# A seed copied into an accumulation bank, and later slots for the turned inverses, in the gate stage of an RWKV-7 and attention encoder layer

## Chip, cores and metric

The kernel runs as one program on 1 core of one Trainium2 chip. The metric is the device time of one execution in microseconds (us), as the median of several runs; lower is better. TensorE is called PE below, VectorE DVE, ScalarE ACT, GpSimd POOL, and SyncE, which issues the DMAs of this stage, SP.

## The reference, cut to what matters

One encoder layer is applied to two sequences, 1024 tokens and 256 tokens, which the kernel holds side by side as T = 1280 columns of a matrix `xT` with 1024 rows. All arithmetic is fp32. The layer has a recurrent branch (RWKV-7), an attention branch, gates that mix the two, and a feed-forward network:

```python
z = jnp.einsum('btd,dc->btc', x, w_in)
z_rw, q, k, v, gate_logits = jnp.split(z, _offsets(IN_SPLIT), axis=-1)
o_rw = _rwkv7_branch(z_rw, ...)
o_att = _attention_branch(q, k, v, q_norm, k_norm)
gates = jax.nn.sigmoid(gate_logits).reshape(B, T, N_BRANCH, D)
merged = (gates[:, :, 0] * jnp.einsum('btc,cd->btd', o_rw, w_proj_rwkv)
          + gates[:, :, 1] * jnp.einsum('btc,cd->btd', o_att, w_proj_attn))
mix = jnp.einsum('btd,de->bte', merged, w_out)
h = _layernorm(ALPHA * x + mix, ln1_g, ln1_b, LN_EPS)
ff = jnp.einsum('btf,fd->btd', jnp.square(jax.nn.relu(jnp.einsum('btd,df->btf', h, w_ff1))), w_ff2)
return _layernorm(ALPHA * h + ff, ln2_g, ln2_b, LN_EPS)
```

The change lies in the part that computes `gates` (14 of its 16 row blocks of 128; two are done in the stage before). The recurrence of the RWKV branch is computed in chunks of 64 tokens, and each chunk needs the inverse of small triangular matrices. Those inverses don't depend on the gates; the kernel computes them in the same stage, on another engine, while PE computes the gates.

## The kernel before

The program is a row of stages with a barrier of all engines between them: attention, scaled (the inputs of the recurrence), **gate**, state (the recurrence itself), merge, and tail (output projection and feed-forward). `gate_stage` begins at line 990.

**Gate products.** The 14 row blocks are taken in pairs, and each pair with each half of the columns is a *unit*: NU = 14 units, `n` = 0 to 13, with Q = 320 columns to a quarter. A unit computes a 2 by 2 block product with seven products instead of eight, each of 4 matmuls with 320 columns (`product`, L1176; the trace records 8 matmuls for it). The functions `p1`, `p2`, `s1` to `s4` and `t4` issue one product each, and `z1` to `z7` count them. Some products add onto a bank that holds an earlier one: `p1` writes bank `first(n)` (0 or 1 by turns), and `s2`, `s3` and `t4` add to it there; `s1` writes bank `B2` and `s4` adds to it; `p2` has bank `B1` to itself. Between the steps ACT copies the partial results out to SBUF (L1295, counters `e1` to `e7`), POOL adds pairs of them (`add00`, `add01`, `add11`, L1390), ACT applies the sigmoid (`sigmoid`, L1301, or straight from the bank at L1322), and SP stores the quarter to HBM (`gate_out`, L1115). The result (0,0) of a unit is `p1` + `p2`: ACT copies both out (`P1b`, `P2b`), POOL adds them (`add00`), ACT applies the sigmoid in the next unit's turn.

**Operand sums.** POOL also makes the sums of the operands that the seven products need: `tokens` (L1347) for the columns, once for each half, and `weight_sum` (L1377, L1347) for the weights, four to each pair of units.

**Inverses.** Three batches (`BATCH`: 3, 3 and 2 pairs of heads). Each is loaded from HBM, masked by DVE (L1445), turned by PE in transposes of 128 columns (kind `fwd`, L1157) with ACT copying them to `inv` (L1276), and inverted by DVE in one chain of 60 dependent operations (L1464 and L1466 by turns, 120 to 960 elements for each partition), which counts `inverted`. Then PE turns the result back (kind `back`, L1165), ACT copies it to `back` (L1282), makes a re-ordered copy `flip` for the second half of the pieces (`turn`, L1268), and SP stores it (L1100). A *piece* is 4 transposes in one bank; banks 6 and 7 are used by turns, so piece `at` waits on PE until ACT has copied piece `at` - 2.

**The order of the work** is written out by hand. After each product of PE comes a numbered slot (`pieces(s)`; unit `n` begins at slot 3 + 7 n, after its `p1`; then come `s4` and `t4` of the unit before, `s2`, `s1`, `p2`, `s3`), and the table `SLOTS` says which pieces are turned in which slot. ACT runs through the same slots in the same order. A piece whose inverse isn't ready therefore stops PE, and everything behind it. In this version the turning back of the batches begins at slots 34, 55 and 80, in every second slot, and batch 2 is turned forward in slots 50 to 53.

Of the kernel before, what the change touches and what calls it, by code (L numbers as in the profile page):

```python
# [56 lines left out]
def after(eng, sem, n):  # L57

    if n > 0:
        eng.wait_ge(sem, n)  # L60
# [929 lines left out]
def gate_stage(nc, hbm, xT, cst, glob, ring, ahead, pool, ub_ready, late):  # L990

    with Stage(nc, "rg") as st:
# [7 lines left out]
        Tx = st.sb("Tx", 128, 3, 4, Q)  # L1000
        more = st.sb("more", 128, 2 * Q)
        ps = st.psum()
# [6 lines left out]
        part = [pool[:, 2 * UCOLS + Q * i:2 * UCOLS + Q * i + Q] for i in range(9)] + \  # L1009
            [ring[:, 2, Q * i:Q * i + Q] for i in range(3)]  # L1010
        P1b, U3b, X3b, DRb = part[0:2], part[2:4], part[4:6], part[6:8]
        U2b, P5b, P2b = part[8:10], part[10], part[11]
        w_ready, ld_ready = st.sems("w0 w1"), st.sems("ld_ready0 ld_ready1")
# [3 lines left out]
        e1, e2, e3, e4, e5, e6, e7 = st.sems("e1 e2 e3 e4 e5 e6 e7")  # L1017
        g00, g01, g11, s00, s01, s11 = st.sems("g00 g01 g11 s00 s01 s11")
        s_done, t_done = st.sems("s_done t_done")
# [6 lines left out]
        SLOTS = {}  # L1026
        for b, first, n in ((0, 1, 2), (1, 3, 4), (2, 50, 4)):
            for i in range(n):
                SLOTS.setdefault(first + i, []).extend((b, "fwd", g) for g in range(8 // n * i, 8 // n * i + 8 // n))
        for b, first in ((0, 34), (1, 55), (2, 80)):  # L1030
            for i in range(8):
                SLOTS.setdefault(first + 2 * i, []).extend((b, "back", g) for g in (2 * i, 2 * i + 1))
        ORDER = [piece for s in sorted(SLOTS) for piece in SLOTS[s]]

# [41 lines left out]
        def bank(b):  # L1076
            return ps[:, b, 0:Q]
# [7 lines left out]
        def _(sp):  # L1085
# [26 lines left out]
            def gate_out(n, i, j, x, done):  # L1112
                at = H * (n % 2) + Q * j
                sp.wait_ge(done, n + 1)
                sp.dma_start(hbm["gates"][block_of(n, i)][:, at:at + Q], x[n % 2]).then_inc(  # L1115
                    gate_sent[n % 2] if n < NU - 1 else late.last_gate, 16)
# [6 lines left out]
            for n in range(1, NU + 1):  # L1123
# [5 lines left out]
                finished(n)  # L1129
                gate_out(n - 1, 0, 0, P1b, s00)  # L1130
                sp.wait_ge(z4, n)
# [16 lines left out]
        def _(pe):  # L1148
# [44 lines left out]
            def p2(n):  # L1193
                after(pe, e2, n)
                product(bank(B1), weights_of(n // 2, 0, 1), corner(n % 2, 1, 0), z2, True)

# [24 lines left out]
            def t4(n):  # L1221
                tokens_ready(n, 4)
                pe.wait_ge(e7, n + 1)
                product(first(n), weights_of(n // 2, 1, 1), tsum(n, 4), z4, False)

            pe.wait_ge(ahead[2], 16)
            for j, (t0, n) in enumerate(SPANS):
# [32 lines left out]
        def _(act):  # L1260
# [48 lines left out]
            for n in range(NU + 1):  # L1309
                s = 3 + 7 * n  # L1310
                if n < NU:
                    after(act, gate_sent[n % 2], 64 * (n // 2))
                    copy(n, P1b[n % 2], first(n), z1, e1)
                if n:
                    sigmoid(n - 1, P1b, g00, s00)
                pieces(s)
# [19 lines left out]
                if n < NU:  # L1336
                    pieces(s + 4)
                    after(act, g00, n)
                    copy(n, P2b, bank(B1), z2, e2)
                    pieces(s + 5)  # L1340
                    copy(n, U3b[n % 2], first(n), z7, e7)
                    pieces(s + 6)

        @block.gpsimd
        def _(gp):
# [45 lines left out]

            def add00(n):
                add(n, P1b[n % 2], P2b, e2, e1, g00)

            def add11(n):
# [15 lines left out]
            tokens(1, 2)  # L1411
            add00(0)
            tokens(1, 3)
# [4 lines left out]
            for n in range(1, NU + 1):  # L1418
# [13 lines left out]
                if sums:  # L1432
                    for s in (2, 3, 4):
                        weight_sum(p, s)
                if n < NU:
                    add00(n)

# [1474 lines left out]
```

## Time and profile before

| | us |
|---|---|
| runs shown | 3261.92, 3267.58, 3259.46; median 3261.92 |
| the profiled execution's own time | 3262.58 |
| its span in the profile | 3260.4 |
| PE busy | 3132.7 (96%) |
| DVE busy | 1919.9 (59%) |
| ACT busy | 1055.9 (32%) |
| POOL busy | 387.1 (12%) |

The profile shows one execution. Times are in us from its start, durations of single instructions in us in a timeline and in ns in a group. A number in square brackets behind a row is the idle time of the engine just before it, with the line that ended it. "x8" is a count of instructions that the view has merged. Matmuls overlap, so the pace of PE is read from start to start and not from the durations.

### The profile page before, as it was taken

To read this page: it belongs to the slowest core of one execution; us is meant where nothing else is said; L and a number is where in the kernel's file an instruction comes from. 1 tells how busy PE (TensorE), PEld (TensorE's weight loads), DVE (VectorE), ACT (ScalarE), POOL (GpSimd) and SP (SyncE) were. 2 spreads that over 40 slices of the span, in tenths; PEclk is the share of its full clock that TensorE was granted. 3 is DMA by queue.
4 is the path that set the end of the run, shared out by engine and by line. 5 is a ranking of instruction groups with operands and counts; after the bars stand their busy time and mean duration, and the time that the engine had idled before them with its cause. 6 is when DMAs were issued, how large, how long until landed. Compare 5 with 4: busy or idle time off the path is not lost. (4 is left out here: it accounts for less than half of the span.)

```text
span 3260.4 us, 61273 instructions
## 1 busy us (share of the span) xinstructions
PE 3132.7 (96%) x26248; PEld 2098.7 (64%) x26248; DVE 1919.9 (59%) x3037; ACT 1055.9 (32%) x1731; POOL 387.1 (12%) x250
## 2 busy tenths in 40 slices
PE   9999999999999988989999999999999999999997
PEld 4565665545555556777787777667666666666665
DVE  2337762667776699546566565645555456545446
ACT  2327662334333225533443441003311111221111
POOL 0000000000000363300000233324200000300002
PEclk9999999999999999999999999999999999999998
DMA  3222101334453512455565423312122122122121
GB/s 142 58 55 53 46 32 51 118 125 141 153 173 123 209 65 90 160 180 163 165 173 153 173 92 126 140 65 72 59 65 79 63 65 78 59 97 83 60 65 65
DMA packets 225979, 336.98 MB, mean 103 GB/s; under 512 B 56112, under 2 KB 184496, under 8 KB 218672
## 3 DMA queue, kind: packets, MB, share of 16 engines
q1 hardware_dynamic: 225712, 333.08, 31.6%
q8 instruction: 209, 3.42, 0.4%
q14 instruction: 58, 0.48, 0.0%
HBM read 230.13 MB, written 96.34 MB: 100 GB/s over the span
## 5 line engine op out<-in xcount | busy, mean ns | idle before, releaser
L656 PE MATMUL ra_ps<-xT,ring 128*128 128x512 f32 (+1 forms) x1152 | 429.8, 526 | 0.0
L2415 PE MATMUL tl_ps<-merged,pool 128*128 128x320 f32 x1440 | 405.7, 434 | 2.7 <-PEq L108 2.1
L2415 PEld LDWEIGHTS tl_ps<-merged,pool 128*128 128x128 f32 x1440 | 273.9, 191 | 119.2 <-issue 5.2
L656 PEld LDWEIGHTS ra_ps<-xT,ring 128*128 128x128 f32 x1152 | 214.3, 190 | 199.0 <-issue 189.3
L2678 DVE TENSOR_TENSOR oR<-tl_ps,oR 128x320 f32<-128x320 f32 x416 | 202.0, 489 | 151.2 <-PE tl_ps L2415 148.5
L2500 ACT ACTIVATE ring<-tl_ps 128x320 f32<-128x320 f32 x96 | 42.0, 437 | 533.8 <-PE tl_ps L2415 533.8
L2415 PE MATMUL tl_ps<-hold,pool 128*128 128x320 f32 x720 | 202.6, 432 | 0.0
L2684 DVE TENSOR_TENSOR merged<-tl_ps,ring 128x320 f32<-128x320 f32 x96 | 47.2, 491 | 255.5 <-PE tl_ps L2415 140.4
L2415 PE MATMUL tl_ps<-xT,pool 128*128 128x320 f32 x640 | 182.7, 432 | 0.0
L2415 PEld LDWEIGHTS tl_ps<-hold,pool 128*128 128x128 f32 x720 | 136.8, 190 | 57.0
L2415 PE MATMUL tl_ps<-merged,sums 128*128 128x320 f32 x544 | 160.7, 435 | 5.8 <-DVE oR L2676 3.2
L317 PE MATMUL at_ps<-xT,ring 128*128 128x512 f32 (+1 forms) x432 | 159.1, 521 | 0.0
L1586 PE MATMUL rc_ps<-pool 64*128 64x192 f32 x1280 | 151.3, 354 | 7.2 <-DVE rc_ps L1787 3.9
L2415 PEld LDWEIGHTS tl_ps<-xT,pool 128*128 128x128 f32 x640 | 121.6, 190 | 50.7
L1738 DVE TENSOR_TENSOR rc_SC<-rc_ps,cst 128x512 f32<-128x512 f32 x160 | 110.2, 689 | 71.9 <-PE rc_ps L1586 71.9
L342 PE MATMUL at_ps<-at_qk 128*128 128x512 f32 (+1 forms) x288 | 129.1, 585 | 8.8 <-ACT at_p L410 8.3
L2415 PEld LDWEIGHTS tl_ps<-merged,sums 128*128 128x128 f32 x544 | 102.0, 190 | 53.8 <-issue 12.9
L354 PE MATMUL at_ps<-at_turned,at_v 32*128 32x256 f32 x2176 | 129.5, 381 | 4.5 <-DVE at_ot L494 4.1
L354 PEld LDWEIGHTS at_ps<-at_turned,at_v 32*128 32x128 f32 x2176 | 111.3, 185 | 32.4 <-issue 26.4
L317 PEld LDWEIGHTS at_ps<-xT,ring 128*128 128x128 f32 x432 | 82.1, 190 | 72.6 <-issue 68.9
L471 DVE TENSOR_REDUCE at_mx<-at_ps 128x1 f32<-128x1024 f32 (+1 forms) x80 | 84.2, 1052 | 60.8 <-PE at_ps L342 60.7
L2415 PE MATMUL tl_ps<-hold,sums 128*128 128x320 f32 x432 | 119.2, 432 | 0.0
(334 smaller groups left out, 5454.7 us busy)
## 6 DMA issues: line engine op xcount, KB each, us to landing
pool<-ub SPq DMA_DIRECT2D x320, 160.0 KB, 2.8
ub<-ra_ub SPq DMA_DIRECT2D x32, 1280.0 KB, 5.4
pool<-in_w_ff SPq DMA_DIRECT2D x32, 1024.0 KB, 4.8
pool<-in_w_ff SPq DMA_DIRECT2D x64, 512.0 KB, 3.5
ring<-in_w_in SPq DMA_DIRECT2D x38, 512.0 KB, 3.7
pool<-in_w_merge SPq DMA_DIRECT2D x15, 1024.0 KB, 4.9
ub<-ra_v SPq DMA_DIRECT2D x16, 640.0 KB, 6.4
xT<-in_xT SPq DMA_DIRECT2D x15, 640.0 KB, 6.9
```

The costliest lines, as they stand in the source:

```text
L317: last = pe.matmul(ps[:, z_bank(i) + j, 0:n], w[:, i % 3, 128 * k:128 * k + 128], xT[:, k, t0:t0 + n], start=(k == 0), stop=(k == KT - 1))
L342: last = pe.matmul(ps[:, 2 * (t % 2) + b // 512, 0:n], qk[:, h, t0:t0 + 128], qk[:, QH + h // (QH // KVH), k0 + b:k0 + b + n], start=True, ...
L354: last = pe.matmul(ps[:, 4 + i, 0:256], values_of(g, i, j), pT[g % 2][32 * i:32 * i + 32, j].rearrange("p t q -> p (t q)"), start=(j == 0) ...
L471: dve.reduce_max(mx[:, c:c + 1], scores_of(t), AX.X).then_inc(mx_done, 1)
L656: last = pe.matmul(ps[:, bank + j, 0:n], w[c][:, 128 * i:128 * i + 128], xT[:, i, t0:t0 + n], start=(i == 0), stop=(i == KT - 1))
L1586: last = pe.matmul(ps[:, 4 + 2 * (q % 2) + h, 192 * j:192 * j + 192], x[rows, 2 * q + j, CH:3 * CH], x[rows, 2 * q + j, 3 * CH:6 * CH], st ...
L1738: dve.tensor_tensor(SC[g % 2][:, 2 * q:2 * q + 2, :, :], score_view(ps, q, 0, 2 * CH), cst[:, at:at + 128].unsqueeze(1).unsqueeze(1).broad ...
L2415: last = pe.matmul(bank(n, b), lhs(k), rhs(k), start=(fresh and k == 0), stop=(k == d - 1), skip_group_check=True)
L2500: act.activation(cp[n % 2][:, c, :], bank(n, b), ACT.Copy).then_inc(done, 1)
L2678: dve.tensor_tensor(y, bank(n, b), y, ALU.add).then_inc(done, 1)
L2684: dve.tensor_tensor(hidden(n, i, j), bank(n, b), cp[n % 2][:, c, :], ALU.add).then_inc(done, 1)
```

## The change

The addition of (0,0) moves from POOL to PE. ACT copies the result of `p1` into bank `B1` instead of to SBUF, `p2` adds onto it there, and ACT applies the sigmoid straight from the bank. `p2` waits for that copy (`e1`) instead of the copy of the last unit (`e2`). Fourteen `add00` on POOL and fourteen copies `P2b` on ACT go, and with them a scratch buffer and two counters. One matmul with an identity as weights is added at the start of the stage, which writes bank `B1` once.

The slots of the pieces move: turning back begins at slots 41, 66 and 91 (before 34, 55 and 80), the third batch in every slot instead of every second; the third batch is turned forward in slots 58 to 61 (before 50 to 53).

```diff
--- before.py
+++ after.py
@@ -998,7 +998,6 @@
         tmp = st.sb("tmp", 128, 4 * 240)
         back = [st.sb(f"back{i}", 128, 120, 32) for i in range(2)]
         Tx = st.sb("Tx", 128, 3, 4, Q)
-        more = st.sb("more", 128, 2 * Q)
         ps = st.psum()
         flat = [x[:, :, :].rearrange("p a n -> p (a n)") for x in ld]
         low = flip[:, :, :, :].rearrange("p r q c -> p (r q c)")[:, 0:T]
@@ -1007,15 +1006,15 @@
         T1a = pool[:, 0:4 * Q].rearrange("p (k n) -> p k n", n=Q)
         Ty = flat[1].rearrange("p (t k n) -> p t k n", t=3, n=Q)
         part = [pool[:, 2 * UCOLS + Q * i:2 * UCOLS + Q * i + Q] for i in range(9)] + \
-            [ring[:, 2, Q * i:Q * i + Q] for i in range(3)]
+            [ring[:, 2, Q * i:Q * i + Q] for i in range(2)]
         P1b, U3b, X3b, DRb = part[0:2], part[2:4], part[4:6], part[6:8]
-        U2b, P5b, P2b = part[8:10], part[10], part[11]
+        U2b, P5b = part[8:10], part[10]
         w_ready, ld_ready = st.sems("w0 w1"), st.sems("ld_ready0 ld_ready1")
         z_low, low_done, masked, t_ready, t_copied, flipped, inverted, chain = st.sems(
             "z_low low_done masked t_ready t_copied flipped inverted chain")
         z1, z2, z3, z4, z5, z6, z7 = st.sems("z1 z2 z3 z4 z5 z6 z7")
         e1, e2, e3, e4, e5, e6, e7 = st.sems("e1 e2 e3 e4 e5 e6 e7")
-        g00, g01, g11, s00, s01, s11 = st.sems("g00 g01 g11 s00 s01 s11")
+        g01, g11, s01, s11 = st.sems("g01 g11 s01 s11")
         s_done, t_done = st.sems("s_done t_done")
         gate_sent, back_sent, gd_sent = st.sems("gate_sent0 gate_sent1"), st.sems("back_sent")[0], st.sems("gd_sent")[0]
         l_own, l_mixed, l_chain, idents = st.sems("l_own l_mixed l_chain idents")
@@ -1024,12 +1023,14 @@
         BATCH = ((0, 3), (3, 3), (6, 2))
 
         SLOTS = {}
-        for b, first, n in ((0, 1, 2), (1, 3, 4), (2, 50, 4)):
+        for b, first, n in ((0, 1, 2), (1, 3, 4), (2, 58, 4)):
             for i in range(n):
                 SLOTS.setdefault(first + i, []).extend((b, "fwd", g) for g in range(8 // n * i, 8 // n * i + 8 // n))
-        for b, first in ((0, 34), (1, 55), (2, 80)):
+        for b, first in ((0, 41), (1, 66)):
             for i in range(8):
                 SLOTS.setdefault(first + 2 * i, []).extend((b, "back", g) for g in (2 * i, 2 * i + 1))
+        for i in range(8):
+            SLOTS.setdefault(91 + i, []).extend((2, "back", g) for g in (2 * i, 2 * i + 1))
         ORDER = [piece for s in sorted(SLOTS) for piece in SLOTS[s]]
 
         def nth(piece):
@@ -1127,7 +1128,7 @@
                     sp.wait_ge(low_done, 1)
                     sp.dma_start(hbm["gd"], low).then_inc(gd_sent, 16)
                 finished(n)
-                gate_out(n - 1, 0, 0, P1b, s00)
+                gate_out(n - 1, 0, 0, P1b, e2)
                 sp.wait_ge(z4, n)
                 if n % 2 == 0 and n <= 10:
                     weights(n // 2 + 1)
@@ -1191,8 +1192,8 @@
                 product(first(n), weights_of(n // 2, 0, 0), corner(n % 2, 0, 0), z1, True)
 
             def p2(n):
-                after(pe, e2, n)
-                product(bank(B1), weights_of(n // 2, 0, 1), corner(n % 2, 1, 0), z2, True)
+                pe.wait_ge(e1, n + 1)
+                product(bank(B1), weights_of(n // 2, 0, 1), corner(n % 2, 1, 0), z2, False)
 
             def s2(n):
                 sums_ready(n, 2)
@@ -1223,6 +1224,7 @@
                 pe.wait_ge(e7, n + 1)
                 product(first(n), weights_of(n // 2, 1, 1), tsum(n, 4), z4, False)
 
+            pe.matmul(bank(B1), ident, xT[:, 0, 0:Q], start=True, stop=True)
             pe.wait_ge(ahead[2], 16)
             for j, (t0, n) in enumerate(SPANS):
                 for i in range(KT):
@@ -1310,9 +1312,8 @@
                 s = 3 + 7 * n
                 if n < NU:
                     after(act, gate_sent[n % 2], 64 * (n // 2))
-                    copy(n, P1b[n % 2], first(n), z1, e1)
-                if n:
-                    sigmoid(n - 1, P1b, g00, s00)
+                    after(act, e2, n)
+                    copy(n, bank(B1), first(n), z1, e1)
                 pieces(s)
                 if n:
                     copy(n - 1, X3b[(n - 1) % 2], bank(B2), z3, e3)
@@ -1335,8 +1336,8 @@
                     act.activation(low, low, ACT.Sigmoid).then_inc(low_done, 1)
                 if n < NU:
                     pieces(s + 4)
-                    after(act, g00, n)
-                    copy(n, P2b, bank(B1), z2, e2)
+                    act.wait_ge(z2, n + 1)
+                    act.activation(P1b[n % 2], bank(B1), ACT.Sigmoid).then_inc(e2, 1)
                     pieces(s + 5)
                     copy(n, U3b[n % 2], first(n), z7, e7)
                     pieces(s + 6)
@@ -1389,9 +1390,6 @@
                 gp.wait_ge(other, n + 1)
                 gp.tensor_tensor(x, x, y, ALU.add).then_inc(done, 1)
 
-            def add00(n):
-                add(n, P1b[n % 2], P2b, e2, e1, g00)
-
             def add11(n):
                 add(n, U3b[n % 2], P5b, e7, e5, g11)
 
@@ -1409,7 +1407,6 @@
             tokens(1, 1)
             gp.wait_ge(t_copied, nth((1, "fwd", 7)) + 1)
             tokens(1, 2)
-            add00(0)
             tokens(1, 3)
             add11(0)
             tokens(1, 4)
@@ -1432,8 +1429,6 @@
                 if sums:
                     for s in (2, 3, 4):
                         weight_sum(p, s)
-                if n < NU:
-                    add00(n)
 
         @block.vector
         def _(dve):
```

## Rows read from the trace of the kernel before

**Rows 1.** Busy time by engine in four stretches, then granted clock, DMA share, GB/s.

```profile
1138.26:1218.60 80.34, 68.15 (x262) 47.72 (x260) 78.31 (x61) 22.18 (x50) 55.66 (x31) 0.95 0.23 81
1221.62:1287.30 65.68, 55.35 (x255) 40.76 (x253) 63.61 (x60) 35.98 (x57) 28.30 (x17) 0.94 0.29 106
1287.66:1351.65 63.99, 62.88 (x264) 45.66 (x263) 61.93 (x60) 36.24 (x56) 21.79 (x16) 0.96 0.35 128
1351.65:1404.10 52.45, 52.32 (x240) 37.76 (x240) 0.00 (x0) 28.29 (x50) 13.46 (x15) 1.00 0.41 141
```

**Rows 2.** Timeline of PE at its stalls and at the last product.

```profile
1179.27 6.24 PE L1178 MATMUL rg_ps<-xT,pool 128*128 128x320 f32 x16 [4.38 <-ACT pool L1297]
...
1218.76 1.83 PE L1165 MATMUL rg_ps<-cst,rg_inv 120*128 120x120 f32 x8 [7.41 <-DVE rg_inv L1466]
...
1287.42 1.83 PE L1165 MATMUL rg_ps<-cst,rg_inv 120*128 120x120 f32 x8 [10.46 <-DVE rg_inv L1466]
...
1351.78 0.74 PE L1165 MATMUL rg_ps<-cst,rg_inv 80*128 80x80 f32 x8 [1.23 <-DVE rg_inv L1466]
...
1399.65 2.32 PE L1178 MATMUL rg_ps<-xT,rg_ld 128*128 128x320 f32 x8
1401.81 2.32 PE L1178 MATMUL rg_ps<-rg_ld,ring 128*128 128x320 f32 x8
```

**Rows 3.** Timeline of PE where nothing stops it: products and slots with pieces.

```profile
1271.62 1.04 PE L1157 MATMUL rg_ps<-cst,rg_ld 128*80 128x128 f32 x8
1272.49 2.32 PE L1178 MATMUL rg_ps<-rg_Tx,pool 128*128 128x320 f32 x8
...
1305.31 0.99 PE L1165 MATMUL rg_ps<-cst,rg_inv 120*128 120x120 f32 x8
1306.13 2.33 PE L1178 MATMUL rg_ps<-rg_Tx,pool 128*128 128x320 f32 x8
...
1376.33 0.72 PE L1165 MATMUL rg_ps<-cst,rg_flip 80*128 80x80 f32 x8
1376.88 2.36 PE L1178 MATMUL rg_ps<-xT,rg_ld 128*128 128x320 f32 x8
```

**Rows 4.** Groups of POOL instructions from 1138.26 to 1351.65: busy us, mean ns.

```profile
L1390 POOL TENSOR_TENSOR pool<-pool,ring 128x320 f32<-128x320 f32 x27 | 35.3, 1310 | 95.1 <-ACT ring L1297 68.6 <-ACT pool L1297 26.5
L1347 POOL TENSOR_TENSOR pool<-pool 128x512 f32<-128x512 f32 x9 | 18.8, 2112 | 0.1
```

**Rows 5.** Timeline of POOL after the last inverse: an add, a weight sum, a copy.

```profile
1355.75 0.86 POOL L1390 TENSOR_TENSOR pool<-pool 128x320 f32<-128x320 f32 x1 [4.58 <-ACT pool L1297]
1356.57 1.27 POOL L1347 TENSOR_TENSOR rg_ld<-rg_ld,ring 128x512 f32<-128x512 f32 x1
...
1374.40 1.17 POOL L1430 COPY pool<-cst 128x512 f32<-128x512 f32 x2 [1.40 <-PE rg_ps L1178]
```

**Rows 6.** Timeline of the stage's head: PE and DVE.

```profile
1112.88 13.97 PE L1229 MATMUL rg_ps<-xT,ring 128*128 128x512 f32 x32 [3.28 <-PEq L108]
...
1134.10 1.28 DVE L514 SCALAR_TENSOR_TENSOR rg_flip<-rg_ps,glob,rg_flip 128x1023 f32<-128x1023 f32 x1 [3.04 <-ACT rg_flip L1307]
```

**Rows 7.** Timeline of ACT in the first slot of batch 2.

```profile
1352.28 0.77 ACT L1282 ACTIVATE rg_back<-rg_ps 128x320 f32<-128x320 f32 x1 [0.85 <-PE rg_ps L1165]
1352.81 1.99 ACT L1268 ACTIVATE rg_flip<-rg_inv 80x1024 f32<-80x1024 f32 x1
1354.69 0.72 ACT L1282 ACTIVATE rg_back<-rg_ps 128x320 f32<-128x320 f32 x1
1355.19 0.49 ACT L1297 ACTIVATE pool<-rg_ps 128x320 f32<-128x320 f32 x1
```

**Rows 8.** Stores of the turned inverses, KB each and us to landing.

```profile
rb<-rg_back SPq DMA_DIRECT2D x2, 640.0 KB, 4.0
```

**Rows 9.** Timeline of SP: the first transfers of the state stage.

```profile
1407.26 0.92 SPq L1525 DMA_DIRECT2D rc_nb<-nb  x2
```

**Rows 10.** Busy time by engine just after the 4.38 us stall, then granted clock.

```profile
1180.00:1182.00 2.00, 2.00 (x5) 1.31 (x4) 1.97 (x2) 0.80 (x2) 1.73 (x2) 0.50 0.90 174
```

## The prediction

> **What bounds the kernel now.** PE is busy nearly all the time, so the question is which stretches it is not, and what ends them. I read the list of PE's waits over the gate stage, then PE's timeline around each long wait, then the busy times by stretch. PE stops long in four places of this stage [rows 2]: 4.38 us until an ACT copy, and 7.41, 10.46 and 1.23 us until DVE ends an inverse, each time in the first slot that turns a batch back. Outside them PE runs from start to start: a product is 2.155 us (1401.81 - 1399.65 is 2.16), a slot with two pieces turned back 0.82 us (0.55 for the smaller third batch), one with two pieces turned forward 0.87 us [rows 2, 3]. DVE is the opposite: from 1138.26 to 1351.65 it is one chain of three batches of 60 operations with almost no gap, 80.3, 65.7 and 64.0 us long [rows 1], and what lies between is a mask of 3 us. So up to the third inverse DVE sets the time, behind it PE does: the last inverse releases PE at 1351.78, and 22 products and 8 slots with pieces are left (22 x 2.155 + 8 x 0.55 = 51.8 us) until the last product ends at 1401.81 + 2.155 = 1403.96 [rows 2, 3]. A shorter stage needs either a faster DVE chain or less PE work behind its end. The 4.38 us wait sits before the chain's end, so its removal alone buys nothing.
>
> **The change part by part.**
>
> *What PE has left behind the third inverse.* The third batch is turned back 11 slots later. PE, which waits for DVE anyway, does 11 products more before it and 11 fewer after: 11 x 2.155 = 23.7 us. This is the gain, provided that PE reaches slot 91 before the inverse is ready. Does it? PE arrived at slot 34 at 1218.76 - 7.41 = 1211.35. Without the 4.38 us wait (below), and without the 1.77 us that the two products behind it lost (6.24 us for 16 records, against 4.47 at full pace: 4.31 from start to start plus the 0.16 by which a group's duration exceeds its 2.155 us step), it is there at 1205.2, and at slot 41 at 1205.2 + 7 x 2.155 = 1220.3 with the 0.54 below still to be added. The first inverse was ready at 1218.76: at most 2 us of waiting either way. From slot 41 to slot 66 lie 25 products, 8 slots back and 4 forward: 53.9 + 6.6 + 3.5 = 64.0, so 1284.3, against an inverse that was ready at 1287.42: some 3 us of waiting. From there to slot 91, 25 products and 8 slots, 60.5 us: 1347 to 1348, against 1351.78. PE waits 3 to 5 us there, and DVE still sets the moment.
>
> *The addition leaves POOL (14 x add00).* An add takes 1.31 us of POOL on the average while DVE works, 0.86 when DVE is idle [rows 4, 5]: the two engines hold each other up. The three batches give the price, since each is the same 60 operations: (80.34 - 63.99) / (55.66 - 21.79) = 0.48 us of DVE for each us of POOL; the two later batches alone give 1.69 / 6.51 = 0.26 [rows 1]. Before the third inverse 11 of the 14 adds go: 11 x 1.31 = 14.4 us of POOL. But PE is 11 products further when the chain ends, and with it comes POOL work that used to lie behind it: three more adds (3.9), the rest of the last pair's weight sums (about three at 2.11, 6.3, and the end of the first, 0.7) and the two identity copies (1.2) [rows 4, 5]. Net 2.3 us less POOL, so DVE ends 1.1 us earlier. With slopes of 0.26 and 1.0 it is 0.6 and 2.3; a miscount of 5 us of POOL would be 2.4 us either way. I take 1.1.
>
> The Trainium skill has a rule here that speaks for a larger effect: "SBUF — State Buffer", section "Who interferes with whom", says that a Vector instruction with two SBUF inputs and a GpSimd instruction that reads SBUF contend, and that the loser blocks entirely. By that, DVE would lose POOL's whole unhindered time, and the sum, made with 0.86 and 1.27 us a piece, would end 1.7 us earlier instead of 1.1. The trace agrees that they contend, not on the full price (0.48).
>
> On the wait of 4.38 us: ACT stood in `sigmoid` of add00 behind POOL's weight sums, and the copy that PE needed lay behind it on ACT. That sigmoid goes. The next ACT instruction that waits for POOL, the sigmoid of U3b, waits behind the same sums, but what lies behind it is a copy that PE needs only two products later (4.3 us), so at most a few tenths remain. It is all ahead of the chain's end.
>
> *ACT.* Fourteen copies go (10 instructions a unit become 9), the sigmoid of (0,0) moves up one turn, and the copy of the first product now writes a bank. No row shows ACT writing a bank. The nearest is the same copy into SBUF, 0.49 us [rows 7]; I take that, with 0 to twice as the bounds. PE needs it (`e1`) at `s2`, two products later, and at `p2`, four later; only in unit 0 is `p2` next, behind one slot of 0.87 us, which is longer than the copy. Cost nothing; if the copy took twice as long, 0.1 us once. The new wait of ACT for `e2` is for its own earlier instruction. `p2` adds instead of writing: as `s2` does, no cost. SP may store (0,0) earlier.
>
> *The identity matmul.* It stands first on PE in the stage, directly behind the barrier [rows 6]. An eighth of a product is 0.27, and one matmul is two records: 0.54 us. DVE's chain begins behind an ACT copy of PE's first results [rows 6], so PE and DVE both move by 0.54. Cost 0.54 us, 0 if it hides in the barrier.
>
> *The third batch in every slot.* In each of its first four slots ACT does a piece (0.53), a turn (1.88), a piece (0.50) and one copy of a product (0.49) [rows 7]: 3.4 us. PE needs 2.155 + 0.55 = 2.7 and must wait for the bank. 4 x 0.6 = 2.4 us are lost; the other four slots have no turn and lose nothing. The stores of both halves now go out together, some 24 us behind the inverse; one pair lands in 4.0 us [rows 8], two pairs in about 8, so about 32 us behind it. The state stage's first transfer came 1407.26 - 1403.96 = 3.3 us behind the last product [rows 9], so this is covered, by about 2 us.
>
> *The granted clock.* After the 4.38 us wait the clock was 0.50 for a while [rows 10], the lower level of 1.2 GHz, and the products behind it lost 1.77 us. After the wait of 1.23 us nothing was lost: 8 transposes of 0.74 us, as later [rows 2, 3]. The wait at slot 91 (3 to 5 us) lies between. If the clock falls, part of the loss hides in ACT's lag; I add 0.8 us, between 0 and 2.5.
>
> The Trainium skill, "TensorE: Matmul & The Clock Gate", section "HAM oscillation — how this bites in real kernels", says that a gap which is long enough returns PE to half rate and the work behind it starts cold. By that rule without ACT's lag the term would be near 1.8 and the time 1 us longer; the trace agrees at 4.38 us.
>
> *The sum.* The third inverse releases PE at 1351.78 - 1.1 + 0.54 = 1351.2. Behind it: 23.7 (products) + 4.4 (8 x 0.55) + 2.4 (ACT) + 0.8 (clock) = 31.3. The last product ends at 1382.5 instead of 1403.96: 21.5 us gained. The later stages keep their work and order. The profiled execution took 3262.58, so 3241.1, and I say 3241; it stood 0.7 over the median of the runs.
>
> **The rivals.**
>
> *PE becomes the bound.* If DVE's chain ends 6 us or more earlier than I have it, no wait is left and PE alone sets the end: slot 91 at 1220.3 + 64.0 + 60.5 + 0.54 = 1345.3, the tail without the clock 30.5, the last product's end 1375.8, so 3234. For it: 14.4 us of POOL removed at 0.48 would be 6.9 if nothing came in its place. Against it: the weight sums that come forward.
>
> *The chain gets longer.* PE runs ahead, POOL's work lies closer together, and DVE loses nearly the whole of it. Eight us later means 3249. For it: the first batch, with the densest POOL work, is the longest [rows 1]. Against it: the total is smaller.
>
> *No gain: the third chain starts late.* Its forward pieces are now at slot 61. They ended at 1272.49 before [rows 3]; now they end at 1220.3 + 20 x 2.155 + 6.6 + 3.5 = 1273.5, some 13 us before DVE needs them. Were PE 35 us late there, the chain would end 21.5 us late, and the time would be 3262.6.
>
> *Slower: the tail runs at the lower clock.* The waits for ACT in slots 91 to 94 break up PE's work. If the clock falls and stays low to the stage's end, its 28.1 us become 56.2 and the end moves to 1351.2 + 56.2 + 2.4 = 1409.8: 5.9 us slower than before, 3268. It decides once some four fifths of the tail run low. Against it: PE would still be some 80% busy in those four slots, and busy without a gap behind them.
>
> **How the numbers follow.** Forecast 0.78; PE the bound 0.07; longer chain 0.09; no gain 0.03; slower 0.03, for the most part within 0.3%. About 0.3% (9.8 us) is what a measurement of this kernel can tell from no change. Faster 0.94, same 0.05, slower 0.01. The range takes the bounds: chain 3 us earlier and a tail of 28.1 + 0.5 gives 3235; chain 2 later and a tail of 34 gives 3247.
>
> **What would show it.** The changed profile should have no long wait for ACT near the first weight sums; PE waits of under 2, about 3 and 3 to 5 us at the three turns; a chain ending near 1351; POOL with 28 adds; short waits of PE for ACT's copies in slots 91 to 94; and about 31 us from the third inverse to the last product. It is wrong if that chain ends over 4 us away from 1351, or if the tail is far from 31.

## The result and the profile after

The changed kernel takes 3246.59 us (median of 8 runs, 3236.99 to 3253.49) where the kernel before, run beside it, takes 3265.88 us (8 runs, 3259.46 to 3269.8). The ratio is 0.9943, with a 95% interval of 0.9927 to 0.9959: 19 us less, 13 to 24 by the interval. The forecast was 3241, a gain of 21.5; the gain came, the absolute time lies at the upper edge of the range. The profiled execution took 3245.93 us, its span 3243.7.

Busy time by engine in the changed kernel (window and its length, then PE, PE's weight loads, DVE, ACT, POOL, each with its instructions, then granted clock, DMA share, GB/s). The first three lines are the three batches on DVE, the fourth is what PE has left behind the third inverse; they answer to [rows 1].

```profile
1142.09:1219.00 76.91, 76.08 (x299) 53.98 (x298) 74.88 (x60) 22.65 (x51) 49.46 (x27) 1.00 0.25 88
1222.09:1285.46 63.37, 63.37 (x295) 47.17 (x294) 61.33 (x60) 39.06 (x61) 21.35 (x14) 1.00 0.37 135
1285.85:1351.54 65.69, 63.07 (x274) 45.78 (x272) 63.65 (x60) 35.95 (x55) 25.23 (x18) 1.00 0.37 130
1351.54:1384.90 33.36, 32.53 (x152) 23.27 (x152) 0.00 (x0) 21.46 (x32) 3.45 (x4) 0.90 0.42 152
```

PE is now busy through all three batches: over the first it goes from 68 of 80 us to 76 of 77, and over the second it doesn't stop. DVE's column reads as before, some 200 us of work with hardly a gap. What is left behind the third inverse fell from 52.45 to 33.36 us, and in that line the clock is 0.90 instead of 1.00.

PE's timeline at its stops (start, duration, engine and line, operation, shape, records; in brackets the wait and its releaser), the answer to [rows 2]. Line numbers are those of the kernel that ran: a product is L1178 before and L1179 here.

```profile
1113.24 1.41 PE L1227 MATMUL rg_ps<-xT,cst 128*128 128x320 f32 x2 [3.27 <-PEq L108]
...
1176.40 2.42 PE L1179 MATMUL rg_ps<-rg_Tx,pool 128*128 128x320 f32 x8 [0.41 <-POOL pool L1348]
1183.29 2.39 PE L1179 MATMUL rg_ps<-rg_Tx,pool 128*128 128x320 f32 x8 [0.17 <-ACT pool L1299]
...
1346.60 2.32 PE L1179 MATMUL rg_ps<-xT,rg_ld 128*128 128x320 f32 x8
1351.68 1.30 PE L1166 MATMUL rg_ps<-cst,rg_inv 80*128 80x80 f32 x8 [2.77 <-DVE rg_inv L1461]
1352.78 4.55 PE L1179 MATMUL rg_ps<-xT,ring 128*128 128x320 f32 x8
1357.12 1.19 PE L1166 MATMUL rg_ps<-cst,rg_inv 80*128 80x80 f32 x8
1358.15 2.36 PE L1179 MATMUL rg_ps<-rg_Tx,rg_ld 128*128 128x320 f32 x8
1360.35 0.44 PE L1166 MATMUL rg_ps<-cst,rg_inv 80*128 80x80 f32 x4
1361.04 0.49 PE L1166 MATMUL rg_ps<-cst,rg_inv 80*128 80x80 f32 x4 [0.26 <-ACT rg_back L1284]
...
1382.69 2.32 PE L1179 MATMUL rg_ps<-rg_ld,ring 128*128 128x320 f32 x8
```

The waits of 4.38, 7.41 and 10.46 us are gone. The wait at the third inverse is still there, 2.77 us, so DVE still sets the moment: 1351.68, where it was 1351.78. The last product starts at 1382.69 and ends one step of 2.16 later, at 1384.85, against 1403.96. Two things are new: the slot and the product behind the wait take 1.10 and 4.34 us from start to start, twice their pace of 0.55 and 2.155, and the next slots are split in two by short waits for ACT.

For what follows, each profile is cut into four terms of the gate stage. *Head*: from PE's first matmul of the stage to the first gate product. *Chain*: from DVE's first operation of batch 0 to the end of batch 2. *Tail*: from the start of the third turn's first slot to the end of the last product. *Stage*: from PE's first matmul to the end of the last product. For the changed kernel these are 1139.46 - 1113.24 = 26.22; 1351.54 - 1142.09 = 209.45; 1384.85 - 1351.68 = 33.16 (rounded once); 1384.85 - 1113.24 = 271.61. The labels in the first column are those of the experiments below.

```text
profile             head   chain   wait at turn 3   tail    stage
before              22.75  213.37       1.23        52.18   291.08
before_again        25.65  211.58       1.67        52.18   292.18
after               26.22  209.45       2.77        33.16   271.61
again               23.30  211.44       4.23        33.12   270.63
slots_only          25.76  216.71       3.08        33.38   278.61
seed_only           23.29  205.40       0           52.16   286.11
pool_load           24.75  217.18       5.48        32.20   276.90
slot92              23.29  211.46       2.07        29.74   267.25
slot93              24.77  210.53       0           27.67   266.06
slot93_late_ident   24.22  211.31       0           27.38   266.02
```

### The profile page after: what moved, and what is told of

The parts are those of the page before. It is cut to its first block and busy times, and to the rows that moved or that the text cites. A ratio compares the mean times of both kernels' runs of the same rounds, so it can differ in the third digit from the quotient of the medians.

```text
span 3243.7 us, 61223 instructions
## 1 busy us (share of the span) xinstructions
PE 3136.3 (97%) x26250; PEld 2100.3 (65%) x26250; DVE 1916.9 (59%) x3037; ACT 1051.5 (32%) x1717; POOL 372.1 (11%) x236
```

## The experiments

The runs were made in two groups, each with runs of the kernel before beside it: 3266.95 us (17 runs) for *again*, *slots_only*, *seed_only* and *slot92*, 3264.52 us (9 runs) for the others. A gain is counted from the kernel before of its own group.

### The two parts apart: again, slots_only, seed_only

The theory: DVE's chain sets the end, and the gain is the 11 products that PE now does ahead of the third turn. The rivals: the gain is the removed wait of 4.38 us, or the add that POOL no longer does. The change falls into two halves that run alone. *again* is the changed kernel once more.

> The changed kernel once more, as the yardstick of this call. The theory (DVE's chain of inverses sets the end of the gate stage; the gain is PE work moved ahead of the chain's end) expects 17 to 21 us under the kernel before, a wait of PE of 2 to 5 us before the third inverse, and about 33 us from there to the last product. What it leaves open is the head of the stage: if the slow 3.5 us there belong to the identity matmul, they come again; if they are the clock's phase, the head varies from run to run.

Measured: 3244.41 us, ratio 0.9928 (0.9916 to 0.9940). A gain of 22.5 us, 1 more than the forecast's 21.5 and above the 17 to 21 expected.

*slots_only* is the kernel before with the new slots and nothing else:

```diff
-        for b, first, n in ((0, 1, 2), (1, 3, 4), (2, 50, 4)):
+        for b, first, n in ((0, 1, 2), (1, 3, 4), (2, 58, 4)):
...
-        for b, first in ((0, 34), (1, 55), (2, 80)):
+        for b, first in ((0, 41), (1, 66)):
...
+        for i in range(8):
+            SLOTS.setdefault(91 + i, []).extend((2, "back", g) for g in (2 * i, 2 * i + 1))
```

> The kernel before with the new slots alone; the addition stays on POOL and its copy on ACT. The theory expects most of the gain: 11 products (23.7 us) move ahead of the third inverse, but the POOL work that comes forward with them (12 us at 0.48) makes the chain end some 6 us later, so 13 to 18 us under the kernel before. The rival, that the addition's move off POOL and the end of the 4.38 us wait carry the gain, expects at most 6 us, and the 4.38 us wait of PE for ACT still in the profile under both.

Measured: 3254.34 us, ratio 0.9955 (0.9943 to 0.9968), 12.6 us less than before by medians: just under the 13 to 18 of the theory, twice the 6 of the rival.

*seed_only* is the other half: the copy into the bank, the identity matmul, no add on POOL, and the three lines of slots as they were.

> The changed kernel with the old slots; only the addition has moved to PE. The theory expects no wait of PE for ACT near the first weight sums, longer waits for the inverses in its place, a chain that ends 3 to 7 us earlier for the 11 adds that are gone, and so 2 to 7 us under the kernel before. The rival expects 12 us or more.

Measured: 3262.46 us (12 runs), ratio 0.9986 (0.9977 to 0.9994), 4.5 us less, inside the 2 to 7 of the theory and far from the 12 of the rival.

PE's timeline at the stops of slots_only:

```profile
1181.79 6.24 PE L1180 MATMUL rg_ps<-xT,pool 128*128 128x320 f32 x16 [4.46 <-ACT pool L1299]
...
1356.49 1.30 PE L1167 MATMUL rg_ps<-cst,rg_inv 80*128 80x80 f32 x8 [3.08 <-DVE rg_inv L1468]
```

and of seed_only:

```profile
1216.34 1.83 PE L1164 MATMUL rg_ps<-cst,rg_inv 120*128 120x120 f32 x8 [11.64 <-DVE rg_inv L1459]
...
1283.56 1.83 PE L1164 MATMUL rg_ps<-cst,rg_inv 120*128 120x120 f32 x8 [9.72 <-DVE rg_inv L1459]
...
1346.52 0.72 PE L1164 MATMUL rg_ps<-cst,rg_inv 80*128 80x80 f32 x8
```

slots_only keeps the wait for ACT (4.46 us) and gains most of the time; seed_only has lost that wait, and PE stands 11.64 us at the first inverse, where it stood 7.41 [rows 2]: the removed wait comes back one stop later. So the wait is not where the gain is. What seed_only does gain is its shorter chain, 205.40 us instead of 213.37 and 211.58 in the two profiles of before, and it can't use the whole of it: the third inverse ends at 1343.89, and PE reaches that turn only at 1346.52, 2.6 us later. And slots_only shows what the new slots cost without the other half: the tail falls to 33.38, but the chain grows to 216.71. Busy time by engine over that chain, first slots_only, then seed_only:

```profile
1139.78:1356.49 216.71, 207.56 (x876) 150.21 (x876) 210.29 (x189) 102.34 (x180) 114.35 (x71) 0.99 0.31 111
```

```profile
1138.49:1343.89 205.40, 183.79 (x781) 134.20 (x780) 199.12 (x189) 91.47 (x151) 86.61 (x51) 0.95 0.30 106
```

POOL is the fifth busy time: 114.35 and 86.61 us. In the profile of before it is 55.66 + 28.30 + 21.79 = 105.7 [rows 1]. So 8.6 us more of POOL go with 3.3 more of chain (0.39), and 19.1 less with 8.0 less (0.42).

### The add on POOL by itself: pool_load

The changed kernel does its old number of POOL adds again, at their old 14 places, on data that nobody uses and nobody waits for. If POOL holds DVE up, the chain gets longer; if only the old chain of waits mattered, nothing happens.

```diff
+            def load00(n):
+                gp.wait_ge(e2, n + 1)
+                gp.tensor_tensor(spare[:, :], xT[:, 0, 0:Q], xT[:, 1, 0:Q], ALU.add)
...
+            load00(0)
...
+                if n < NU:
+                    load00(n)
```

> The changed kernel, with an addition of the same size put back on POOL at each of the 14 places where the old one stood; nobody waits for it and its result isn't used. The theory expects DVE's chain to grow from 211.4 to 216 to 219 us (11 adds of 1.31 us at 0.48 are 6.9), PE's wait before the third inverse to grow by as much, and the time to grow by 5 to 7 us against the changed kernel. The rival, that POOL's load doesn't matter and the 4.38 us wait was the point, expects no change, since nothing waits for these adds.

Measured: 3252.8 us (4 runs, 3244.23 to 3255.17), ratio 0.9958 (0.9942 to 0.9974): a gain of 11.7 us, where again had 22.5. That is a larger loss than the 5 to 7 us expected, and its interval overlaps the 0.9927 to 0.9959 of the first measurement of the changed kernel, so the times alone don't give the size. In the profile the stage is 5.3 and 6.3 us longer than in after and again. Over its chain, pool_load ahead of the changed kernel's second profile (again):

```profile
1139.20:1356.38 217.18, 206.04 (x877) 149.15 (x875) 210.73 (x189) 98.20 (x167) 113.17 (x72) 0.99 0.32 114
```

```profile
1136.01:1347.45 211.44, 205.69 (x878) 149.44 (x876) 205.17 (x189) 98.27 (x168) 101.26 (x61) 1.00 0.32 116
```

POOL is busy 11.9 us longer and the chain is 5.7 us longer: 0.48 us of DVE for each us of POOL. Against the other profile of after (POOL 97.44 over its whole chain, 209.45 long) it is 7.7 for 15.7, 0.49. The group of these adds (line, engine, operation, shapes, count, then busy us and mean ns):

```profile
L1396 POOL TENSOR_TENSOR rg_spare<-xT 128x320 f32<-128x320 f32 x12 | 14.8, 1231 | 46.1 <-ACT pool L1341 46.1
```

By the Trainium skill, "SBUF — State Buffer", section "Who interferes with whom", a VectorE instruction with two SBUF inputs contends with a GpSimd instruction that reads SBUF, and contention is an exclusive lock. If DVE stood still for the whole of each add, these 12 adds would take 10.3 us from it, an estimate from the unhindered 0.86 us of [rows 5]. They took 5.7 to 7.7: the direction is the page's, the size here is half to three quarters of that. POOL bears a part too: it was busy 14.8 us with these adds instead of 10.3.

### The third turn one or two products later: slot92, slot93

PE waits at slot 91 in both profiles of after, and the clock falls behind that wait. Turning later does one or two more products first. For it: no wait and no lower clock. Against it: the turned results are stored later, and the state stage reads them.

```diff
-            SLOTS.setdefault(91 + i, []).extend((2, "back", g) for g in (2 * i, 2 * i + 1))
+            SLOTS.setdefault(92 + i, []).extend((2, "back", g) for g in (2 * i, 2 * i + 1))
```

and with 93 for slot93.

> The changed kernel with the third batch turned back from slot 92 instead of 91. The theory expects that PE's wait before the third inverse shrinks from 2.8 to about 0.6 us, so that the clock stays up behind it: the end comes earlier by one product and by the 3.2 us that the lower clock cost, 2 to 5 us under the changed kernel. The rival, that the stores of the inverses already set the end of the stage, expects no change or a loss, with the state stage's first transfer later behind the last product than 3.3 us.

Measured: 3243.79 us, ratio 0.9926 (0.9914 to 0.9937), against 3244.41 for again: 0.6 us less, not the 2 to 5 expected, and a difference that the intervals don't resolve. PE's wait before the inverse is 2.07 us and not 0.6. The expectation started from the 2.77 us of after; with the stage's head at full pace, as here and in again, one product less than again's 4.23 leaves 4.23 - 2.155 = 2.07.

> The changed kernel with the third batch turned back from slot 93. In the profile of the changed kernel PE would reach that slot 0.1 us after the inverse. The theory expects no wait there and the clock up behind it, a tail of some 26 us (9 products, 8 slots of 0.55, 2 us for ACT), and the last gate product 6 to 7 us earlier than in the changed kernel, 3 to 4 earlier than with slot 92; in the time 4 to 7 us under the changed kernel. The rival, that the last stores then set the end of the stage, expects the state stage's first transfer 4 us or more behind the last product.

Measured: 3238.35 us, ratio 0.9921 (0.9907 to 0.9934). It is the shortest time of all; its interval overlaps that of again, so the order of the two rests on the profiles of the stage (266.06 against 270.63 and 271.61) rather than on the times. Against slot92's 267.25 the stage is 1.2 us shorter, where 3 to 4 were expected.

PE's timeline behind the third inverse in slot92:

```profile
1350.02 1.21 PE L1166 MATMUL rg_ps<-cst,rg_inv 80*128 80x80 f32 x8 [2.07 <-DVE rg_inv L1461]
1351.02 3.61 PE L1179 MATMUL rg_ps<-rg_Tx,rg_ld 128*128 128x320 f32 x8
1354.47 0.72 PE L1166 MATMUL rg_ps<-cst,rg_inv 80*128 80x80 f32 x8
```

and in slot93:

```profile
1349.45 2.32 PE L1179 MATMUL rg_ps<-rg_Tx,rg_ld 128*128 128x320 f32 x8
1351.60 0.72 PE L1166 MATMUL rg_ps<-cst,rg_inv 80*128 80x80 f32 x8
1352.16 2.36 PE L1179 MATMUL rg_ps<-xT,ring 128*128 128x320 f32 x8
...
1359.54 0.50 PE L1166 MATMUL rg_ps<-cst,rg_inv 80*128 80x80 f32 x4 [1.29 <-ACT rg_back L1284]
```

In slot93 PE runs from a product into the first slot without a stop, at 0.56 us, full pace. Waits for ACT stay (0.48, 1.29, 0.26 and 0.36 us), and part of the second is new: ACT stood 0.89 us for a store of gates before a copy, in ACT's timeline of slot93:

```profile
1356.12 0.42 ACT L1299 ACTIVATE rg_ps<-rg_ps 128x320 f32<-128x320 f32 x1 [0.89 <-DMA gates<-pool]
```

The tail falls from 33.16 to 27.67 us: 4.3 us are the two products that now lie ahead of the inverse, the other 1.2 are what the clock, which stays up, and ACT's hold come to together. The later stores are no loss, by SP's timeline of slot93:

```profile
1376.62 0.47 SPq L1101 DMA_DIRECT2D nb<-rg_back  x1
...
1382.55 0.92 SPq L1520 DMA_DIRECT2D rc_nb<-nb  x2
```

The last product of slot93 ends at 1379.27 (1377.12 + 2.15), the state stage's first transfer goes out 3.28 us behind it, as before (3.3, [rows 9]).

### The head of the stage: before_again, slot93_late_ident

The changed kernel's head was 3.5 us longer than before's, and the identity matmul accounts for 0.54 of it in the forecast. *before_again* is the kernel before, unchanged, profiled a second time; *slot93_late_ident* is slot93 with that matmul behind PE's first results instead of directly behind the barrier, where PE waits for ACT:

```diff
-            pe.matmul(bank(B1), ident, xT[:, 0, 0:Q], start=True, stop=True)
             pe.wait_ge(ahead[2], 16)
...
+                    pe.matmul(bank(B1), ident, xT[:, 0, 0:Q], start=True, stop=True)
```

> The kernel before, for a second profile of it. In the first one the stages behind the gate stage took 1856.4 us from the last gate product to the end of the span, in the five profiles of other versions 1858.9 to 1863.4, though nothing changed there. If this is the clock's phase in a run, this profile lies near 1859 to 1863 as well; if the change itself slows the later stages, it lies near 1856.

Measured: 3271.11 us, span 3268.9, one execution; head 25.65. From the last gate product, which ends at 1404.23, to the end of the span it is 1864.7 us, like the 1859 to 1863 of the other versions and not like the 1856.4 of the first profile of before: no sign that the change slows the later stages.

> As slot93, and the identity matmul moved behind the first results of the stage, ahead of a place where PE waits 1.03 us for ACT. The theory expects the head of the stage (PE's start to the first gate product) to shrink from 23.3 to 22.75 us with the clock up, as in the kernel before, and the time by 0.5 us, which is less than the interval. If the matmul costs more where it stands, the head shrinks by more.

Measured: 3240.52 us, ratio 0.9923 (0.9909 to 0.9937); head 24.22. Against slot93's 3238.35 and 24.77 this settles nothing on the time: the clock was low in a part of both heads, and 0.5 us is below what the runs resolve. The trace of slot93_late_ident shows where the matmul goes:

```profile
1132.44 0.70 PE L1234 MATMUL rg_ps<-xT,cst 128*128 128x320 f32 x2
...
1134.51 1.19 PE L1158 MATMUL rg_ps<-cst,rg_ld 128*120 128x128 f32 x8 [0.49 <-ACT rg_inv L1278]
```

It takes 0.53 us from start to start, and the wait behind it is 0.49 us instead of the 1.03 of the other versions. So in that place it costs next to nothing.

PE's first lines of the stage, before_again ahead of again:

```profile
1112.05 16.87 PE L1229 MATMUL rg_ps<-xT,ring 128*128 128x512 f32 x32 [3.27 <-PEq L108]
```

```profile
1110.09 0.78 PE L1227 MATMUL rg_ps<-xT,cst 128*128 128x320 f32 x2 [3.27 <-PEq L108]
1110.70 13.90 PE L1231 MATMUL rg_ps<-xT,ring 128*128 128x512 f32 x32
```

The same 32 records take 16.87 us in the unchanged kernel here and 13.97 in [rows 6]; again has them at 13.90 although the identity matmul stands ahead of it. So the 3 us belong to the execution and not to the change: behind the same barrier wait of 3.27 us the clock is low in some executions and full in others. The matmul's own price is the difference between heads at full pace: 23.30 (again) and 23.29 (seed_only, slot92) against 22.75, 0.55 us.

before_again shows one more thing: how much a stage that nobody touched varies. Over the state stage and the first 8 to 11 us of the merge stage, up to the same product there (busy time by engine, then granted clock), before, before_again, slot93 and slot93_late_ident:

```profile
1408.00:1850.50 442.50, 404.45 (x12703) 343.21 (x12704) 266.35 (x564) 172.45 (x365) 9.97 (x5) 0.98 0.57 162
```

```profile
1408.30:1857.30 449.00, 405.91 (x12702) 344.33 (x12703) 264.90 (x562) 172.75 (x365) 8.08 (x5) 0.99 0.55 158
```

```profile
1383.30:1824.30 441.00, 405.08 (x12702) 343.69 (x12703) 266.82 (x564) 172.75 (x365) 10.00 (x5) 0.99 0.57 164
```

```profile
1381.30:1836.20 454.90, 414.62 (x12702) 351.49 (x12703) 266.84 (x564) 172.60 (x365) 10.03 (x5) 0.96 0.55 159
```

The instructions are the same, the lengths run from 441.0 to 454.9. In the longest the clock is 0.96 instead of 0.99 and PE's busy time 10 us longer; between the first two PE's busy time differs by 1.5 only, and the other 5 us are time in which PE isn't busy. What causes that was not tried.

## Why the prediction was right or wrong

**Right: what bounds the stage, and so the gain.** DVE's chain sets the third turn's moment, and the products moved ahead of it are the gain. The tail fell by 52.18 - 33.16 = 19.0 us, and the stage by 19.5 in the profile of after and by 20.5 in again, against 21.5. By medians the gain is 19.3 and 22.5. That the 4.38 us wait was worth nothing by itself is shown by seed_only and slots_only together. What failed are two terms of the sum, the base and the clock.

**Wrong: the base.** The forecast subtracted from one profiled execution, 3262.58 us, and let the range speak of the change alone. Over more runs the kernel before stands at 3265.88, 3266.95 and 3264.52. In the profiled execution its state stage was one of the short ones (442.5, by the windows above; the ten profiles have 441.0 to 454.9, their median is 447.7). That is the likely cause; the executions without a profile can't show it. Of the 5.6 us by which 3246.59 exceeds 3241, 3.3 are this and 2.2 the gain. In the second measurement 3244.41 exceeds it by 3.4: 4.4 from the base, and a gain larger by 1. So the step that failed is the one that gave no term to how far one execution stands from the median; the median of the three runs shown stood 0.7 us from it, and that was taken as enough. The upper end of the range is also off by its own terms: an inverse at 1351.2 + 2 and a tail of 34 end the stage at 1387.2, a gain of 16.8, which is 3245.8 and not 3247; the measured 3246.59 lies above that.

**Mis-sized: the clock behind the third turn.** 0.8 us was put down, as what is left when a part of the loss hides in ACT's lag. 3.2 were lost, of which 2.4 were left. Busy time and granted clock of after just behind that wait:

```profile
1351.68:1355.00 3.32, 3.32 (x13) 2.54 (x14) 0.00 (x0) 2.51 (x3) 0.00 (x0) 0.50 1.00 316
1355.00:1358.20 3.20, 3.20 (x14) 2.31 (x13) 0.00 (x0) 1.31 (x3) 0.00 (x0) 0.52 0.48 168
```

The clock is 0.50 and 0.52, the lower level of 1.2 GHz, for 6.5 us; the two slots and the product in it take 1.10 + 4.34 + 1.03 = 6.47 instead of 3.26: 3.2 us are lost, where the forecast went by the 1.77 lost behind the 4.38 us wait [rows 10]. Of these 0.8 hide in ACT's lag, by which ACT's hold in the later slots comes out under the forecast (below); 2.4 are left, three times what was put down and just inside the stated bound of 2.5. In slot92 more of the loss hides: its first slot and product take 1.00 + 3.45 us instead of 2.71, and yet its tail of 29.74 is no longer than slot93's with one product added, 27.67 + 2.155 = 29.83 (in which up to 0.89 are ACT's wait for a store).

The rule of "TensorE: Matmul & The Clock Gate", section "HAM oscillation — how this bites in real kernels" in the Trainium skill, that the work behind a long enough gap starts cold, holds here at 2.77 us, and at 2.07 in slot92. At 1.23 and 1.67 us in the two profiles of before nothing was lost. But the length of the wait alone doesn't decide it: behind a wait of 2.59 us, at the second turn of pool_load, the clock stayed at 1.00 (PE's timeline, then busy time and granted clock):

```profile
1290.20 1.01 PE L1167 MATMUL rg_ps<-cst,rg_inv 120*128 120x120 f32 x8 [2.59 <-DVE rg_inv L1469]
```

```profile
1290.20:1292.00 1.80, 1.80 (x12) 1.56 (x13) 1.66 (x8) 1.16 (x2) 0.00 (x0) 1.00 0.03 9
```

So these runs don't tell from its length whether a wait between 2 and 3.3 us costs anything.

**Mis-sized the other way: ACT's hold.** 2.4 us forecast; by the forecast's own figures, 3.4 against 2.7 us a slot, it should have been 4 x 0.7 = 2.8. In after the slots behind the slow stretch take 1.03, 1.05 and 1.16 us instead of 0.55, which is 1.6 us; the first slot's hold disappears in the slow product. The tail in all is 33.2 instead of 31.3: 2.4 more for the clock counted whole (3.2 against 0.8), 0.8 less for ACT, 0.3 in products that start a few hundredths later. In slot93, where the clock stays up, four slots take 1.25, 2.06, 1.03 and 1.38 us instead of 0.55: 3.5 us, which is 2.8 and most of the 0.89 for the store of gates.

**POOL's relief: the price held, the amount was larger.** The slope of 0.48 was read from the three batches [rows 1]; the experiments that change POOL's work give 0.39 to 0.49. The net amount was forecast at 2.3 us of POOL and 1.1 of the chain. It shows when profiles with like heads are compared. With the head at full pace (before and again) POOL is busy 105.7 and 101.26 us in the chain, and the chain is 213.37 and 211.44; with a slow head (before_again and after) it is 101.13 and 97.44, and 211.58 and 209.45. So 4.4 and 3.7 us of POOL less go with 1.9 and 2.1 us of chain. The split that the forecast made, 6.9 us for the adds alone if nothing takes their place, is seed_only's: 6.2 to 8.0.

**The waits at the three turns.** Forecast under 2, about 3 and 3 to 5; there are 0, 0 and 2.77 in after, and 1.42, 0 and 4.23 in again. The second fails in both because batch 1 ends early (63.37 us in after and 60.7 in again instead of 65.7); in after PE is late as well, by its slow head. It costs nothing, being ahead of the chain's end.

**The head.** 0.54 forecast, 0.55 measured between heads at full pace. The 2.9 us more in the profile of after are the clock behind the barrier, which before_again has too. From PE's start to the third turn after needs 1351.68 - 1113.24 = 238.4 us, the forecast had 1351.2 - 1112.88 = 238.3. That agreement is in part luck: the head is 2.9 us longer than forecast and the chain 2.8 shorter, 209.45 instead of 212.3. The two go together. POOL's first sums don't wait for PE; in before, before_again, after and again they start 1.7 us behind PE's first matmul, whatever its clock:

```profile
1114.54 3.02 POOL L1347 TENSOR_TENSOR pool<-xT 128x640 f32<-128x640 f32 x2 [602.10 <-DMA gates<-ra_rs]
```

```profile
1113.70 3.03 POOL L1347 TENSOR_TENSOR pool<-xT 128x640 f32<-128x640 f32 x2 [602.07 <-DMA gates<-ra_rs]
```

```profile
1114.91 3.03 POOL L1348 TENSOR_TENSOR pool<-xT 128x640 f32<-128x640 f32 x2 [602.11 <-DMA gates<-ra_rs]
```

```profile
1111.76 3.03 POOL L1348 TENSOR_TENSOR pool<-xT 128x640 f32<-128x640 f32 x2 [600.41 <-DMA gates<-ra_rs]
```

So a chain that starts late meets less of POOL's work: 3.8 us less in after than in again, and 4.6 less in before_again than in before, with a chain that is 2.0 and 1.8 us shorter. No run tested this by itself.

**Stores, and the copy into the bank.** Covered, as forecast: the state stage's first transfer goes out 3.27 us behind the last product. The wait for ACT near the first weight sums shrank to a few tenths (0.41 for POOL and 0.17 for ACT, above).

**The rivals.** "PE becomes the bound" would need a chain 6 us shorter; it did not come in the changed kernel, though slot93 comes near it by taking PE's wait away, and in seed_only PE is the later of the two. "The chain gets longer" is what slots_only shows on its own, and is answered by the add's removal. The two halves, 12.6 and 4.5 us, are less than the 19.3 and 22.5 of the whole: in seed_only PE comes 2.6 us too late to the third turn to use the shorter chain, with the new slots it is there in time. "The third chain starts late" and "the tail stays cold" did not occur; the clock was back by 1358.2.

## What to carry to other kernels

When one engine's chain sets a moment and another engine waits for it, move the second engine's independent work ahead of that moment until the wait is gone (beyond that nothing was tried), and price the chain against what the move pulls into its time: here 0.39 to 0.49 us of DVE for each us of POOL. A wait that is left over can cost more than itself by the clock of the work behind it, 3.2 us behind 2.77 here, though some of that may hide behind another engine; so aim at none. And take the base of a forecast from several executions: a stage that wasn't touched differed by 14 us between two of them.

## What the runs showed of the hardware

Behind a wait of PE of 2.07 us the granted clock fell (0.53 and 0.61 in the 4 us behind it, in slot92), behind one of 2.77 us the fall cost 3.2 us; behind one of 2.59 us, in pool_load, it stayed at 1.00, and waits of 1.23 and 1.67 us cost nothing. The barrier wait of 3.27 us lowered the clock in some executions and not in others, with the same program. A copy by ACT into a bank is no dearer than one into SBUF: in after the 14 copies into the bank took 439 ns on the average, the others 446 and 443.

```profile
L1299 ACT ACTIVATE pool<-rg_ps 128x320 f32<-128x320 f32 x35 | 15.6, 446 | 38.9 <-PE rg_ps L1179 38.9
L1299 ACT ACTIVATE ring<-rg_ps 128x320 f32<-128x320 f32 x21 | 9.3, 443 | 23.5 <-PE rg_ps L1179 23.5
L1299 ACT ACTIVATE rg_ps<-rg_ps 128x320 f32<-128x320 f32 x14 | 6.2, 439 | 19.1 <-PE rg_ps L1179 19.1
```
